# A hybrid attention and expert block: attention scores two steps ahead, half swap by shuffle, bias rows in another place, expert scatter two experts on, output in quarters

### Which function is being tuned?

```python
def nsa_attention(q, ...):                      # 8 heads, 2 groups, three branches
    q_rot = partial_rope(q, pos)                # first 32 of 128 features
    k_slc, k_win = partial_rope(k_slc, pos), partial_rope(k_win, pos)
    ...
    o_c = masked_softmax(q @ kc * scale) @ vc   # 15 compressed keys
    o_s = masked_softmax(q_rot @ ks * scale) @ vs
    o_w = masked_softmax(q_rot @ kw * scale) @ vw
    return gate0 * o_c + gate1 * o_s + gate2 * o_w

def partial_rope(x, pos):
    x1, x2 = xr[..., :half], xr[..., half:]
    rot = concatenate([x1 * cos - x2 * sin, x2 * cos + x1 * sin])

def moe_ffn(h, ...):                            # 32 experts, top 4
    gu = xb @ w_gate_up[e] + b_gate_up[e]       # 1024 x 2048
    y = clamped_swiglu(gu) @ w_down[e] + b_down[e]   # 1024 x 1024
    out = segment_sum(y * row_gate, row_tok)

return rms_norm(x + moe_ffn(rms_norm(x)), final_norm_g)
```

### What does the change do?

The rotation by a matmul with a matrix becomes a shuffle of partitions on VectorE. The causal mask is added to the diagonal block in PSUM, and the exponentials read PSUM with the scale. Scores, maxima and exponentials run two steps ahead of the transposes, the first one ahead of the compressed softmax. The bias split starts after the attention products, with its scratch in unit 4 (the fifth), and the load queue waits for it before unit 4 instead of before unit 0. The scatter of expert e stands in the gate and up of expert e + 2. The last unit comes in four loads, and the last addition, the norm and the store go by halves of a tile.

```diff
-        bt0 = MT_END + 2 * TT * KV
+        bt0 = 4 * UW
@@ sync
                 if n == GU_BEFORE:
                     sp.wait_ge(s["pv_ok"], 4)
-                    sp.wait_ge(s["prep_ok"], 1)
                     sp.wait_ge(s["mixed"], 4)
                     for i in range(4):
                         unit(i)
                 if n == DN_BEFORE:
+                    sp.wait_ge(s["prep_ok"], 1)
                     for i in range(4, 6):
                         unit(i)
...
+            sp.wait_ge(s["unit_used"], last - UNITS + 1)
+            for k in range(4):
+                sp.dma_start(units[last % UNITS][:, k * D:(k + 1) * D], stream[last][:, k, :]).then_inc(ring_in[k], 16)
...
+            for i in range(2 * TT):
+                t, h = i // 2, slice(i % 2 * 512, (i % 2 + 1) * 512)
+                sp.wait_ge(s["fin_ok"], i + 1)
+                sp.dma_start(a["out"][0, t * P:(t + 1) * P, h], X[:, t, h]).then_inc(s["out_out"], 16)
@@ tensor
             compress(0)
-            for r in range(2):
-                rotate(r)
             compress(1)
...
+            pe.wait_ge(s["rope_ok"], 6)
+            scores(0)
             pe.wait_ge(s["w2_ok"], 1)
...
             fill(cs_goal)
+            pe.wait_ge(s["cs_max"], 1)
+            scores(1)
             pe.wait_ge(s["cs_ok"], 1)
...
-            scores(0)
             for g in range(GROUPS):
                 for j in range(4):
                     i = 4 * g + j
-                    if i < 7:
-                        scores(i + 1)
                     fill(step_goal[i][0])
+                    if i < 6:
+                        scores(i + 2)
                     turned(i)
...
                 for q in range(4):
+                    if q == 2 and e >= 2:
+                        scatter(e - 2)
                     if q == 3 and e:
                         turn(e - 1)
...
                 down(e)
-                if e:
-                    scatter(e - 1)
             turn(NE - 1)
             scatter(NE - 2)
             down(NE - 1)
@@ scalar
+                    o = 1024 + 2 * (i % 2) * 512 + h * w
+                    last = fn(st["S"][:, h, 0:w], psum[:, o:o + w], ACT.Exp, scale=SCALE, bias=smx[:, i % 2, h:h + 1], accum_out=ssum[:, i % 2, h:h + 1])
...
                     out(step_goal[i][0])
                     turned(i)
+                    if i < 6:
+                        exps(i + 2)
...
+            act.preload_act_table_set("natural_log_exp_and_others")
             with act.If(many > CAP):
...
-            act.preload_act_table_set("natural_log_exp_and_others")
-            act.wait_ge(s["fin_acc"], 1)
-            for t in range(TT):
-                norm(4, t, X, hT[:, :, :].rearrange("p (t k) n -> p t (k n)", t=TT))
+            for i in range(3):
+                square(i)
+            inverse_root(0)
+            square(3)
+            inverse_root(1)
@@ vector
-                dve.wait_ge(s["rope_mm"], r + 1)
+                dve.stream_shuffle(rt2, src, [*range(ROT // 2, ROT), *range(ROT // 2)])
                 tt(rt1, src, mid(cos, 2), ALU.mult)
-                tt(rt2, PB[2 + r % 2][0:ROT, :].rearrange("p (a b) -> p a b", b=SEQ), mid(sin, 2), ALU.mult)
+                dr()
+                tt(rt2, rt2, mid(sin, 2), ALU.mult)
...
-                if i >= 2:
-                    dve.wait_ge(s["tp_mm"], i - 1)
-                src = psum[:, o:o + REP * w].rearrange("p (a b) -> p a b", b=w)
-                dst = st["S"][:, :, 0:w]
+                sco = psum[:, o:o + REP * w].rearrange("p (a b) -> p a b", b=w)
                 if i < 8:
-                    m = C[:, K_CAUSAL - (n - 1) * P:K_CAUSAL + P]
-                    stt(dst, src, SCALE, mid(m, REP), ALU.mult, ALU.add).then_inc(s["sc_read"], 1)
+                    tt(sco[:, :, w - P:w], sco[:, :, w - P:w], mid(C[:, K_CAUSAL:K_CAUSAL + P], REP), ALU.add)
...
             for i in range(8):
-                if i < 7:
-                    maxima(i + 1)
                 weights(i)
+                if i < 6:
+                    maxima(i + 2)
@@ gpsimd
-            pool.wait_ge(s["w1_act"], 2)
+            pool.wait_ge(s["pv_ok"], 4)
             for c in range(3):
```

More of the change, by code:

```diff
@@ L49 @@
 C_MB = C_MA + D
-K_ID, K_TRIU, K_STRICT, K_ONES, K_ZERO, K_CAUSAL, K_IOTA, K_CMPA = (P * i for i in range(8))
+K_ID, K_TRIU, K_STRICT, K_ONES, K_CAUSAL, K_IOTA, K_CMPA = (P * i for i in range(7))
 K_CMPM = K_CMPA + TT * NCMP
@@ L57 @@
 NK = K_SEL + NE
-R_ROT, R_COS, R_SIN = 0, ROT, ROT + SEQ
-NR = ROT + 2 * SEQ
+R_COS, R_SIN = 0, SEQ
+NR = 2 * SEQ
 SLOT = 256
@@ L85, in constants @@
     half = ROT // 2
-    for m in range(half):
-        r[m + half, R_ROT + m] = -1
-        r[m, R_ROT + m + half] = 1
     freq = np.exp(np.float32(-math.log(500000.0)) * np.arange(half, dtype=np.float32) * np.float32(2.0 / ROT))
@@ L91, in constants @@
     r[:, R_COS:R_COS + SEQ] = np.tile(np.cos(ang), (2, 1))
-    r[:, R_SIN:R_SIN + SEQ] = np.tile(np.sin(ang), (2, 1))
+    r[:, R_SIN:R_SIN + SEQ] = np.concatenate([-np.sin(ang), np.sin(ang)], 0)
     return c, lv, r
@@ L308, in build @@
         u_mm u_ok w_ok s_mm s_ok ws_mm vn_ok o_mm sqo_ok so_mm lno_ok oa_ok
-        blk_ok h1_ok sel_mm s1g_ok w1_act w2_mm w2_ok qcopy rope_mm rope_ok
-        sc_mm sc_read mx_ok ex_ok pn_ok tp_mm tp_taken cs_mm cs_max cs_exp cs_ok ct_mm ct_ok pv_mm pv_ok
+        blk_ok h1_ok sel_mm s1g_ok w1_act w2_mm w2_ok qcopy rope_ok
+        sc_mm mx_ok ex_ok pn_ok tp_mm tp_taken cs_mm cs_max cs_exp cs_ok ct_mm ct_ok pv_mm pv_ok
         xq_mm xq_ok
@@ L314, in build @@
         gf_in pg_ok pgd_ok gat_mm xg_ok pgt_mm pgt_ok gu_taken act_g act_s h_ok ht_mm ht_ok y_ok scat acc_ok unit_used
-        bsel_ok fin_acc fin_ok
+        bsel_ok fin_acc fin_sq fin_sum fin_ok
         x_w x_sel x_gat x_xg x_pgt x_gu x_y x_done""".split()
@@ L388, in build @@
         steps = [sparse_step(i) for i in range(8)] + [memory_step(t) for t in range(2)]
+        fsq = small[:, 80:84].rearrange("p (t i) -> p t i", t=TT)
         smx, ssum = small[:, 64:72].rearrange("p (a b) -> p a b", a=2), small[:, 72:80].rearrange("p (a b) -> p a b", a=2)
@@ L448, in _ @@
             sp.wait_ge(s["lg_mm"], 2)
-            for n in range(8, len(stream)):
-                unit(n)
+            unit(8)
             sp.wait_ge(s["pass_ok"], 1)
             many = sp.value_load(npass[0:1, 0:1], min_val=0, max_val=SEQ)
+            last = len(stream) - 1
+            for n in range(UNITS, last):
+                unit(n)
+            sp.wait_ge(s["unit_used"], last - UNITS + 1)
+            for k in range(4):
+                sp.dma_start(units[last % UNITS][:, k * D:(k + 1) * D], stream[last][:, k, :]).then_inc(ring_in[k], 16)
             with sp.If(many > CAP):
@@ L462, in _ @@
                             sp.dma_start(units[4 + j].rearrange("p (k n) -> p k n", k=4), w).then_inc(s["x_w"], 16)
-            for t in range(TT):
-                sp.wait_ge(s["fin_ok"], t + 1)
-                sp.dma_start(a["out"][0, t * P:(t + 1) * P, :], X[:, t, :]).then_inc(s["out_out"], 16)
-            sp.wait_ge(s["out_out"], 16 * TT)
+            for i in range(2 * TT):
+                t, h = i // 2, slice(i % 2 * 512, (i % 2 + 1) * 512)
+                sp.wait_ge(s["fin_ok"], i + 1)
+                sp.dma_start(a["out"][0, t * P:(t + 1) * P, h], X[:, t, h]).then_inc(s["out_out"], 16)
+            sp.wait_ge(s["out_out"], 32 * TT)
         @block.tensor
@@ L732, in fold @@
                 mm(PB[4 + v][:, SEQ:SEQ + GROUPS * NCMP], h1[:, v, :], C[:, K_SEL:K_SEL + GROUPS * NCMP]).then_inc(s["sel_mm"], 1)
[L734 to L739, removed]
             pe.wait_ge(s["oa_ok"], 4)
-            pe.wait_ge(s["rope_in"], 16)
             compress(0)
-            for r in range(2):
-                rotate(r)
             compress(1)
-            for r in range(2, 4):
-                rotate(r)
             fold(0)
             compress(2)
-            for r in range(4, 6):
-                rotate(r)
             compress(3)
@@ L763, in _, with scores @@
             fill(w2_goal)
+            def scores(i):
+                st = steps[i]
+                w = st["n"] * P
+                if i >= 2:
+                    pe.wait_ge(s["ex_ok"], i - 1)
+                for h in range(REP):
+                    o = 1024 + 2 * (i % 2) * 512 + h * w
+                    last = mm(psum[:, o:o + w], st["q"](h), st["k"](h)[:, 0:w])
+                last.then_inc(s["sc_mm"], 1)
+            pe.wait_ge(s["rope_ok"], 6)
+            scores(0)
             pe.wait_ge(s["w2_ok"], 1)
@@ L949, in dn_bias, with dn_unit_mm @@
                     mm(PB[3][64 * c:64 * c + CAP, :], bselv[0:3 * NE, (e % 4) * CAP:(e % 4 + 1) * CAP], bspl[:, 2 * D + c * 512:2 * D + (c + 1) * 512], True, False)
-            def dn_unit_mm(w, j):
+            def dn_unit_mm(w, j, ready=None):
                 for k in range(4):
+                    if ready:
+                        ready(k)
                     for c in range(2):
@@ L966, in gather @@
```

(121 more changed lines are left out.)

1 line of the change is left out of this document (removed).

### What did one profiled run look like?

How to read it: one execution, slowest core, us unless ns; L and a number is a source line. 1 busy time by engine, 2 the same in 40 slices (tenths; PEclk the granted TensorE clock), 3 DMA queues, 4 the chain that set the end, 5 groups by cost and what they waited for, 6 DMA issues and landing times.

```text
span 1480.8 us, 16864 instructions
## 1 busy us (share of the span) xinstructions
PE 1383.1 (93%) x7164; PEld 770.0 (52%) x7164; DVE 435.3 (29%) x859; ACT 212.0 (14%) x441; POOL 69.9 (5%) x69
## 2 busy tenths in 40 slices
PE   9999999998899999999999899998998998989986
PEld 8887988877678884344343233333332332333322
DVE  3654750244321232123122122212221212122213
ACT  3124213212330210000000000000000000000002
POOL 1222000006100000000000000000000000000000
PEclk9999999999999999999999999999999999999999
DMA  7443333363127748999999999999999999999994
GB/s 243 150 142 114 114 114 108 111 217 117 57 86 280 274 170 367 429 427 429 430 429 426 430 430 428 429 429 428 428 429 429 427 430 429 428 430 430 428 429 184
DMA packets 91886, 470.57 MB, mean 318 GB/s; under 512 B 8187, under 2 KB 63828, under 8 KB 67236
## 3 DMA queue, kind: packets, MB, share of 16 engines
q1 hardware_dynamic: 88500, 468.02, 77.6%
q0 software_dynamic: 656, 1.27, 0.3%
q10 hardware_dynamic: 2656, 0.19, 0.1%
HBM read 468.39 MB, written 1.05 MB: 317 GB/s over the span
## 4 chain that ended last, share of the span: by engine, by line
PE 58%; DMA 34%; DVE 6%; ACT 1%; issue 1%; DVEq 0%; ACTq 0%
PE psum L472 56%; DMA early<-in_w_gate_up 21%; DMA ring<-in_w_gate_up 8%; DMA early<-in_w_down 5%; DVE early L1363 2%; PE psum L476 2%; DVE mb L1489 1%; DVE small L1590 1%; DVE early L1369 0%; ACT big L1061 0%; DVE small L1366 0%; ACT early L1061 0%; DVE small L1363 0%; DVE big L1363 0%; DVE X L1363 0%
## 5 line engine op out<-in xcount | busy, mean ns | idle before, releaser
L472 PE MATMUL psum<-early,big 128*64 128x512 f32 (+1 forms) x2096 | 467.0, 590 | 40.2 <-DMA early<-in_w_gate_up 21.4
L472 PEld LDWEIGHTS psum<-early,big 128*64 128x64 f32 (+1 forms) x2096 | 145.7, 137 | 324.4 <-issue 242.7
L472 PE MATMUL psum<-spare,ring 128*128 128x256 f32 (+1 forms) x1152 | 245.9, 371 | 0.0
L472 PEld LDWEIGHTS psum<-spare,ring 128*128 128x128 f32 x1152 | 207.7, 192 | 29.2 <-issue 3.7
L472 PE MATMUL psum<-ring,big 128*64 128x512 f32 (+1 forms) x864 | 195.1, 548 | 14.0 <-DMA ring<-in_w_gate_up 8.6
L1366 DVE TENSOR_SCALAR big<-psum 128x512 f32<-128x512 f32 x64 | 41.2, 686 | 480.1 <-PE psum L472 480.1
L1061 ACT ACTIVATE big<-psum 128x512 f32<-128x512 f32 x108 | 62.6, 596 | 777.9 <-PE psum L472 402.9
L1363 DVE TENSOR_TENSOR X<-X,psum 128x1024 f32<-128x1024 f32 (+1 forms) x72 | 80.8, 1158 | 230.7 <-PE psum L472 230.7
L472 PEld LDWEIGHTS psum<-ring,big 128*64 128x64 f32 (+1 forms) x864 | 81.8, 148 | 111.6 <-issue 78.0
L472 PE MATMUL psum<-big 128*128 128x128 f32 (+1 forms) x768 | 128.1, 395 | 1.4 <-ACT big L1061 1.4
L472 PEld LDWEIGHTS psum<-big 128*128 128x128 f32 (+1 forms) x768 | 83.7, 193 | 54.1 <-issue 52.5
(11 more groups left out here) (170 smaller groups left out, 726.4 us busy)
## 6 DMA issues: line engine op xcount, KB each, us to landing
early<-in_w_gate_up SPq DMA_DIRECT2D x86, 2048.0 KB, 38.6
early<-in_w_down SPq DMA_DIRECT2D x43, 2048.0 KB, 40.1
ring<-in_w_gate_up SPq DMA_DIRECT2D x32, 2048.0 KB, 39.1
ring<-in_w_in SPq DMA_DIRECT2D x34, 1024.0 KB, 5.1
spare<-in_w_down SPq DMA_DIRECT2D x11, 2048.0 KB, 39.6
ring<-in_w_down SPq DMA_DIRECT2D x10, 2048.0 KB, 40.2
spare<-in_w_gate_up SPq DMA_DIRECT2D x10, 2048.0 KB, 37.5
ring<-in_xattn_w_kv SPq DMA_DIRECT2D x4, 1024.0 KB, 5.1
```

What stands on the lines that cost most here:

```text
L472: return pe.matmul(out, lhsT, rhs, start=start, stop=stop)
```

### How fast was the old version?

| | us |
|---|---|
| median of 3 runs | 1482.55 |
| lowest, highest | 1475.11, 1483.62 |
| profiled execution | 1482.73 |
| its span in the trace | 1480.8 |
| TensorE busy | 1383.1 (93%) |
| VectorE busy | 435.3 (29%) |
| ScalarE busy | 212.0 (14%) |
| GpSimd busy | 69.9 (5%) |

### Did it help?

The kernel now needs 1.5% less time.

| | before | changed |
|---|---|---|
| median, us | 1483.09 (4 runs, 1475.11 to 1485.83) | 1458.20 (4 runs, 1457.17 to 1460.88) |
| profiled execution / its span, us | 1482.73 / 1480.8 | 1460.88 / 1459.1 |
| TensorE busy, us | 1383.1 | 1373.2 |

The ratio of the runs is 0.9847, 95% interval 0.9812 to 0.9883. The medians lie 24.9 us apart, the two spans 21.7 (the profiled execution is the slowest of the changed kernel's four).

What follows compares the result with a forecast made beforehand. TensorE was taken to bound the front up to about 555 us, and DMA streaming the expert weights the rest. Softmax steps 8, rotations 2, scatter 2 and end 3 made 15 us off 1482.55: 1467 us, between 1459 and 1477.

Steps and rivals of the forecast that it cites:

- The bias split: Softmax steps: the bias preparation, beside which a 128x4 multiply takes 1.99 us, leaves this stretch; no separate size.
- What binds: Whole block: TensorE to about 555 us, then expert weights at 429 GB/s; front gains move the end one for one.
- moving the scatter: Steady part: worth nothing there, since DMA binds.
- The softmax steps: Eight steps, 350 to 450 us: scores two ahead save 8 of TensorE's 11.6 us idle, waiting for VectorE and ScalarE.
- The strongest way to slower: Front: the later bias preparation's 43 us double beside 8 MB of weights, the front stalls, 1500 us; slower given chance 0.05.
- The rotations: Front: six rotation matmuls go from TensorE to VectorE, by estimate 2 us saved.
- the halves: After the last down projection: overlapping halves and an earlier table load save 3 of 12.1 us, by estimate.
- Moving the scatter of expert 29: Kernel's end: this scatter, 1.99 us, leaves the last turn; counted as 2 us.
- The quarters of the last unit: Last down projection, 7.04 us without a wait: its quarters gain nothing by themselves.
- The table load: Kernel's end: loading it earlier, together with overlapping halves, saves 3 us.

### Why was the prediction right in direction and short by ten?

The change made the kernel 24.9 us faster, 1483.09 to 1458.20 (ratio 0.9847, 0.9812 to 0.9883). The forecast was 15 us, 1467, with a range from 1459, which the median undercuts by 0.8.

**What binds: right.** It was said that the expert weights stream at full DMA from about 555 us on and that a gain of the front moves the end one for one. From the issue of the tenth weight unit, where the stream begins, to the end it took 921.8 us before and 920.2 with the change, and 917.0 to 922.6 in five further kernels with parts put back. The tenth unit was issued at 559.0 us before and at 538.9 with the change. That moving the scatter gains nothing inside the stream holds too: from the tenth unit to the end of expert 30's down projection it took 898.4 us with the change and 898.3 with the scatter alone put back.

**The softmax steps: right mechanism, mis-sized.** Forecast: 8 of the 11.6 us of TensorE's idle time in 350 to 450 us. Measured: the steps shrank by 18.9 us, 79.0 to 60.1, of which 13.5 are gaps, 2.2 the scores of the first step, which now stand ahead of the stretch (moved, not saved), and 3.2 matmuls at a higher clock. The forecast named VectorE and ScalarE in turn as what TensorE waited for; in the trace VectorE came last in eight waits, 13.9 us, and ScalarE in 0.6 us of the steps. The term of 8 us was too small for two reasons. The window cut off part of the stretch (it began at 343.5), and two steps of lead closed nearly all the gaps, not two thirds. And the clock, for which the forecast had no term, went with the gaps: the granted clock over the steps was 0.96 before and 1.00 after, 1.00 being the higher of its two levels, 2.4 GHz. With one step of lead in place of two, and the rest of the change kept, the steps took 70.8 us and the kernel 1472.87: **the second step of lead is the main cause, 10.8 us of the steps and 14.7 between the medians**. The 14.7 are not the lead alone: in the profiled run 6.1 us of it lay ahead of the steps, where the clock was lower, and 3.6 us less were lost from the first weight unit to the tenth. With the bias split beside the steps in both kernels, the second step of lead was worth 13.7 us of the steps (74.9 to 61.2). The Trainium skill says in "TensorE: Matmul & The Clock Gate", Part 1, that activity releases the throttle of the array; the trace agrees as far as it goes: over the steps 0.96 with 14.5 us of gaps before, 0.98 with 8.5 in the kernel with one step of lead and with 12.9 in that with the early split as well, 1.00 with 1.0 in the changed one.

**The bias split: right that it slowed VectorE, wrong that its move would gain.** The split is GpSimd's preparation of the experts' bias rows. A multiply of 128x4 had taken 1.99 us beside it, and the forecast counted its leaving the steps as a help within the 8. With the split put back beside the steps the small operations were slow again (1.15, 1.00 us against 0.17), but the steps took only 1.2 us longer, because with two steps of lead they are off the path; with one step of lead the same split cost 4.1 us (70.8 to 74.9). The Trainium skill says in "GPSIMD Engine Reference", section 1 (Specifications), that GpSimd shares its SBUF interfaces with VectorE, with contention for some of VectorE's instructions and not for all. The trace agrees: only while the split runs are the multiplies slow, in all three kernels where it lies beside the steps (up to 1.99, 1.15 and 1.00 us), and the reciprocal between them stays at 0.17 us.

**The strongest way to slower came true in a small way.** It was said that the late split could stall the front by doubling beside 8 MB of weights, to 1500 us. It took 54 us in place of 44 and delayed no unit by itself: it ended at 461 us, ahead of the fifth unit's issue at 466. What hurt were its row loads beside the units. The second and third 5 us behind the first unit's issue, in the changed kernel (357 and 346 GB/s, the last column) and with the split alone put back (434 and 423):

```profile
441.18:446.18 5.00, 5.00 (x25) 4.41 (x24) 0.69 (x1) 0.00 (x0) 0.00 (x0) 1.00 1.06 357
446.18:451.18 5.00, 5.00 (x25) 4.38 (x25) 0.69 (x1) 0.95 (x1) 0.00 (x0) 1.00 0.97 346
...
442.00:447.00 5.00, 5.00 (x25) 4.41 (x24) 0.69 (x1) 0.00 (x0) 0.00 (x0) 1.00 1.03 434
447.00:452.00 5.00, 5.00 (x25) 4.41 (x24) 0.69 (x1) 0.93 (x1) 0.00 (x0) 1.00 0.99 423
```

GpSimd computed nothing in these 10 us, it waited for its loads, so its arithmetic is not the cause. In the four kernels of this case with the late split the two stretches had 325 to 369 GB/s, the query weights landed after 12.3 to 14.0 us and TensorE waited 1.6 to 3.1 us for them; in the three with the early split it was 408 to 442 GB/s, 10.6 to 10.9 us and no wait. In the changed kernel the wait was 3.1 us, and the clock fell to 0.73 in the 5 us around its end. From the first unit to the tenth the change lost 4.9 us against before and 7.5 against the kernel with the split put back. Of the 7.5, 2.8 are gaps and 4.7 the same 544 matmuls at a clock of 0.95 in place of 1.00; the clock also fell twice in this stretch in the kernel before, whose split was early, so not all of it belongs to the split. With the split alone put back the kernel took 1454.41 us, 3.8 less than the change. By the medians that part of the change is a loss; its size is not settled, as the runs overlap (1453.22 to 1458.85 against 1457.17 to 1460.88).

**The rotations: a term too small.** Forecast 2 us; the twelve records of 593 ns were 5.7 us of TensorE without a gap, and the row for them stood in the trace of before. With the matmuls put back, the stretch ahead of the steps grew by 6.5 us, but the whole time by 3.6 only. In the profiled run 6.4 us less were lost from the first weight unit to the tenth, where the wait for the query weights was shorter and the clock did not fall, and 3.2 us less from there to the end; why the rotations should bear on either is not shown. (The stretch ahead of the steps shrank by 3.9 us with the change and not by 6.5, since the 2.2 us of first scores moved into it.)

**The end: the scatter right, the halves wrong.** Moving the scatter of expert 29 out of the last turn was to give 2 us; with the gates' turn, which moved along, it gave 3.4 (13.3 to 9.9 us between the last two down projections). The quarters of the last unit gained nothing, as was said: the last projection ran 7.04 us without a wait, as before. The halves of the addition, the norm and the store were to give 3 us. From the end of the last down projection to the end of the span it was 12.1 us before and 11.95 after, 0.2 less. This profile of the changed kernel is the odd one: in the five kernels with parts put back, which have the same program from there on, it was 10.96 to 11.04, so the halves are worth 1.1 us there; the other 0.9 lies at its last stores (median from issue to landing 2.9 us, against 2.1 to 2.2 in the five). Before (timeline, end):

```profile
1469.70 1.28 ACT L1352 ACT_TABLE_LOAD   x1 [0.37 <-issue]
...
1470.57 2.35 DVE L1363 TENSOR_TENSOR X<-X,psum 128x1024 f32<-128x1024 f32 x2 [7.55 <-PE psum L472]
1473.00 1.06 ACT L1061 ACTIVATE spare<-X 128x1024 f32<-128x1024 f32 x1 [2.01 <-DVEq L1808]
...
1476.49 1.28 DVE L1369 SCALAR_TENSOR_TENSOR X<-X,stat,mb 128x1024 f32<-128x1024 f32 x1 [0.30 <-ACT stat L1061]
```

After:

```profile
1447.81 1.28 ACT L1339 ACT_TABLE_LOAD   x1
...
1449.01 2.48 DVE L1377 TENSOR_TENSOR X<-X,psum 128x512 f32<-128x512 f32 x4 [7.52 <-PE psum L476]
1449.73 0.63 ACT L1059 ACTIVATE spare<-X 128x512 f32<-128x512 f32 x1 [0.63 <-DVE X L1377]
...
1451.95 0.20 ACT L1059 ACTIVATE stat<-stat 128x1 f32<-128x1 f32 x1
...
1452.80 0.16 DVE L1377 TENSOR_TENSOR stat<-small 128x1 f32<-128x1 f32 x1 [1.24 <-ACT spare L1059]
1452.88 2.73 DVE L1383 SCALAR_TENSOR_TENSOR X<-X,stat,mb 128x512 f32<-128x512 f32 x4
1453.65 2.56 SPq L469 DMA_DIRECT2D out<-X  x4
```

The table load had never been on the path: it ended at 1470.98, two microseconds ahead of the first square. The square starts 0.72 us behind the start of the addition in place of 2.43, but ScalarE then has four squares of 0.61 to 0.63 us, each with a read of its sum, in place of two of 1.06, and three of them stand before the first root. The first root was ready at 1452.15, but VectorE began its multiplies only at 1452.88, since the sum for the second tile stands ahead of them in its program and waited for the fourth square. So the last multiply ends 8.5 us behind the down projection in place of 9.1. The issue of the last store ends at 1456.21 and the span 2.9 us later, against 2.7 before.

Sum of the spans: -2.3 at the start, -3.9 ahead of the steps, -18.9 in them, +4.9 from the first unit to the tenth, -1.6 from there on, -21.7 in all (the parts are rounded). The -1.6 are 3.6 gained at the end less 2.0 lost in the stream: from the tenth unit to the end of expert 30's down projection it took 896.4 us before and 898.4 with the change. It was 898.3 to 898.5 in four of the five further kernels and 896.1 with the rotations put back on TensorE; why is open. The first term belongs to no step of the forecast: in the 10 us from 10 to 20 the granted clock was 0.86 before and 1.00 with the change.

### What carries over to other kernels?

Where one engine fills the waits of a softmax pipeline, count the wait at each hand-over over the whole stretch, and allow for the clock: closing 13.5 us of gaps went here with 3.2 us less for the same matmuls. Once the lead is long enough, slow helpers beside it cost little (1.2 us here against 4.1 with a shorter lead), so work that disturbs VectorE may stay there; its loads beside a burst of weights cost TensorE a wait of 1.6 to 3.1 us for the next ones. Splitting a tail into halves gave 1.1 us of the 3 forecast: count the added instructions of each engine first, and see that none of them stands ahead of work that is ready.

### What did the hardware show that was not expected?

The granted clock differs from run to run in the same code. From 10 to 20 us, where the kernels differ in nothing but the size of a table or two, it was 0.86 before, 1.00 in the changed kernel and with the split put back, 0.85 with the rotations put back, and 0.73 to 0.78 in the other three; the last eviction ahead of the compressed attention came at 292.8, 290.5, 290.2, 292.7 and 293.3 to 296.5 us in the same order. Up to six microseconds between two runs thus arose ahead of the steps, so small parts of a change are told apart by stretches cut at the same points of the program rather than by totals.

A like pause was not always followed by a fall. TensorE waits 3.3 us for VectorE in the cross attention's softmax in the kernel before and in the changed one, and the clock of a stretch of 5 us behind it was 0.66 in both; with the split put back the same wait of 3.3 us left it at 1.00, and so did one of 3.7 us with the rotations put back.
